# The unread products at norms and router, in rounds of four 32-column fp32 products

**Profile.** One profiled execution on the slowest core, in us unless ns is written; L12 is line 12 of the kernel. 1 busy time (PEld: TensorE's weight loads), 2 busy tenths in 40 slices (PEclk: granted clock), 3 DMA queues, 4 the chain that ended last, 5 costly groups with the idle time before them and its releaser, 6 DMA issues.

```text
span 1784.6 us, 25322 instructions
## 1 busy us (share of the span) xinstructions
PE 1740.4 (98%) x9235; PEld 1472.8 (83%) x9235; DVE 1485.7 (83%) x1503; ACT 1148.2 (64%) x997; POOL 83.4 (5%) x99
## 2 busy tenths in 40 slices
PE   8999999999999989999999999999999999999997
PEld 8987777999999867777888888888888888888886
DVE  7998886544479988868879889898898898988987
ACT  5466664434354667646767777777777777777775
POOL 0200000000002000000010000000000000000000
PEclk9999999999999999999999999999999999999999
DMA  7644546655256445468989999999999999999994
GB/s 258 209 163 143 167 142 218 209 189 186 82 172 197 166 142 166 142 237 311 369 311 367 394 375 381 394 361 390 383 370 395 375 376 395 358 395 379 372 395 173
DMA packets 243720, 499.96 MB, mean 280 GB/s; under 512 B 20608, under 2 KB 53392, under 8 KB 243520
## 3 DMA queue, kind: packets, MB, share of 16 engines
q1 hardware_dynamic: 237648, 479.66, 74.7%
q0 software_dynamic: 6000, 19.34, 3.7%
HBM read 488.96 MB, written 7.88 MB: 278 GB/s over the span
## 4 chain that ended last, share of the span: by engine, by line
PE 78%; DVE 15%; ACT 4%; issue 2%; DMA 0%; SPq 0%; DVEq 0%; ACTq 0%
PE pair L1005 55%; PE aux L1005 20%; DVE lo_ring L1583 5%; PE pair L1498 1%; ACT hi_ring L562 1%; DVE arena L1701 1%; DVE arena L1827 1%; DVE arena L1841 1%; DVE small L1840 0%; DVE arena L1871 0%; PE aux L1475 0%; DVE mrg L1806 0%; DVE arena L1772 0%; DMA raw_ring<-in_w_in 0%; PE aux L1468 0%
## 5 line engine op out<-in xcount | busy, mean ns | idle before, releaser
L1583 DVE TENSOR_TENSOR lo_ring<-raw_ring,hi_ring 128x2048 fp32r<-128x2048 f32 (+1 forms) x275 | 621.3, 2262 | 114.9 <-ACT hi_ring L562 113.4
L562 ACT ACTIVATE hi_ring<-raw_ring 128x2048 fp32r<-128x2048 f32 (+1 forms) x275 | 520.7, 1895 | 239.2 <-PE pair L1005 164.6
L1583 DVE TENSOR_TENSOR lo_ring<-arena,hi_ring 128x2048 fp32r<-128x2048 f32 x183 | 418.3, 2289 | 76.1 <-ACT hi_ring L562 75.5
L1005 PE MATMUL pair<-lo_ring,hT_hi 128*128 128x512 f32 x1152 | 457.5, 397 | 6.1 <-DVE lo_ring L1583 4.4
L1005 PE MATMUL pair<-hi_ring,hT_hi 128*128 128x512 f32 x1152 | 449.1, 390 | 0.0
L1005 PE MATMUL pair<-hi_ring,hT_lo 128*128 128x512 f32 x1152 | 448.8, 390 | 0.0
L562 ACT ACTIVATE hi_ring<-arena 128x2048 fp32r<-128x2048 f32 x183 | 351.1, 1923 | 138.0 <-PE pair L1005 72.8
L1005 PEld LDWEIGHTS pair<-lo_ring,hT_hi 128*128 128x128 f32 x1152 | 216.3, 188 | 56.4 <-DVE lo_ring L1583 6.4
L1005 PEld LDWEIGHTS pair<-hi_ring,hT_hi 128*128 128x128 f32 x1152 | 216.2, 188 | 46.2
L1005 PEld LDWEIGHTS pair<-hi_ring,hT_lo 128*128 128x128 f32 x1152 | 216.5, 188 | 42.2
L1005 PE MATMUL pair<-hT_lo,hi_ring 128*128 128x256 f32 (+1 forms) x848 | 240.3, 283 | 3.5 <-DVE hT_lo L1624 3.5
(11 more groups left out here) (323 smaller groups left out, 1663.2 us busy)
## 6 DMA issues: line engine op xcount, KB each, us to landing
raw_ring<-in_mu SPq DMA_DIRECT2D x222, 512.0 KB, 5.9
arena<-in_mg SPq DMA_DIRECT2D x220, 512.0 KB, 6.1
raw_ring<-in_w_in SPq DMA_DIRECT2D x120, 512.0 KB, 4.4
arena<-in_md SPq DMA_DIRECT2D x114, 512.0 KB, 6.0
raw_ring<-in_md SPq DMA_DIRECT2D x110, 512.0 KB
raw_ring<-in_w_br SPq DMA_DIRECT2D x32, 512.0 KB, 4.4
raw_ring<-in_w_out SPq DMA_DIRECT2D x16, 512.0 KB, 4.7
raw_ring<-in_fg SPq DMA_DIRECT2D x12, 512.0 KB, 6.5
```

The source lines that it names most:

```text
L562: nc.scalar.activation(hi_ring[:, h, 0:cols], raw(slot)[:, 0:cols], ACT.Copy).then_inc(hi_ready, 1)
L1005: ins = pe.matmul(out, l, r, start=first and n == 0, stop=last and n == 2, skip_group_check=True)
L1583: nc.vector.tensor_tensor(lo_ring[:, h, 0:cols], raw(slot)[:, 0:cols], hi_ring[:, h, 0:cols].bitcast(f32), ALU.subtract).then_inc(lo_ready, 1)
```

**Timings so far.**

- median time: 1787.57 us
- span of the profiled execution: 1784.6 us
- profiled execution's PE busy: 1740.4 us (98%)
- DVE busy: 1485.7 us (83%)
- ACT busy: 1148.2 us (64%)
- mean granted TensorE clock: 0.996
- chain that ended last: PE 78%, DVE 15%, ACT 4%, issue 2%

**Computes.**

```python
for layer in range(2):
    h = rms_norm(x, norm_mix[layer])
    x = x + hybrid_mixer(h, w_in[layer], ...)      # pooling, attention, convolution, state-space branches
    h = rms_norm(x, norm_ffn[layer])
    if layer == 0:
        x = x + swiglu(h, w_gate, w_up, w_down)    # dense, 2816 wide
    else:
        x = x + moe_swiglu(h, router, wg, wu, wd)  # top 2 of 8 experts, 3584 wide
return rms_norm(x, final_norm)
```

**Modification.** Each pair of unread whole-array products (128 x 128 weights of the identity in fp32r, 512 columns moving) becomes one round of four products in plain fp32. Each of the four takes 32 columns of the identity as weights, moves the same 256 columns of constants, and writes its own 32 partitions of the same PSUM tensor. An odd count is rounded up, so 5, 2, 4, 8, 10, 6, 2 products become 3, 1, 2, 4, 5, 3, 1 rounds: 29 rounds for 55 products.

```diff
             def keep(count):
 
-                for _ in range(count):
-                    pe.matmul(pairs[CH_INDEX["out0"] % 2][:, 0:512], ident_r[:, :],
-                              ident_r[:, :].unsqueeze(1).broadcast_to([128, 4, 128]), start=True, stop=True)
+                o = CONSTS["cosq"][0]
+                moving = consts[:, o:o + 512].rearrange("p (g n) -> p g n", g=2)[:, :, 0:128]
+                for _ in range((count + 1) // 2):
+                    for c in range(4):
+                        pe.matmul(pairs[CH_INDEX["out0"] % 2][32 * c:32 * c + 32, 0:256],
+                                  C("ident")[:, 32 * c:32 * c + 32], moving, start=True, stop=True)
```

**Predicted.** Where the change acts, TensorE waits for VectorE and ScalarE. Some 12 sites with a few tenths each, mostly absorbed, plus 0.5 to 1 us on the path and nothing from the clock gave 1788.2 us, between 1785.5 and 1796.

**Effect.** The edit hardly moved the run time (+0.15%).

The kernel with the rounds takes 1790.18 us (median of 20 executions, 1787.26 to 1794.76) against 1787.74 us (20 executions, 1786.13 to 1791.40): ratio 1.0015, 95% interval 1.0009 to 1.0022, so 1.6 to 3.9 us slower. The executions of the new kernel spread wider: 13 of 20 are at 1789.5 us or more, before 4 of 20. Their mean granted clock goes with the time: 0.994 to 0.995 in the seven up to 1788.88 us, 0.990 to 0.991 in the five from 1793.19 us on.

The account below looks back on a forecast made before the run.

Parts of the forecast that it names:

- a round costs what two old products cost: At the norms and router: four quarter products go side by side, so a round costs about 0.45 us.
- The rival in which they run one after another: Quarters don't overlap, so rounds hold TensorE some 30 us longer in all: about 1818 us; slower in any way 21%.
- entering and leaving the quartered array and rounding up: About 0.1 us each way; an odd count adds 0.23 us at three sites; 0.5 to 1 us on the path.
- The step that failed: In the norm and router stretches the clock is 1.00; rounds side by side should hold it, nothing to win back.
- The rival named in the forecast: Chip doesn't count such products as work; clock halves around each norm and the router: about 1800 us; slower in any way 21%.

**Why the prediction was right or wrong.**

The forecast was 1788.2 us, within 0.2% likeliest (72%), with a range of 1785.5 to 1796 us. The measured 1790.18 us against 1787.74 lies in the range and within 0.2%. But it is a slowdown of 1.6 to 3.9 us where the forecast was 0.6 us up, and most of it comes by the clock, which the forecast had put at nothing in its sum and left to a rival. That it still ends within 0.2% is in part luck: a fall of the clock was taken to cost some 12 us (a price that was given without its steps), and the one that came costs less and comes in part of the executions.

- That a round costs what two old products cost (0.45 us predicted) held. One more round of eight records adds 0.43 to 0.44 us in the trace, so the four quarters do run side by side. The rival in which they run one after another, at some 1818 us, did not come.
- That entering and leaving the quartered array and rounding up cost 0.5 to 1 us on the path held in size: 0.26, 0.24 and 0.24 us at the three norms, 0.74 us in all. It is all the quartering's. With whole-array plain fp32 products in the same places, counts rounded up as well, the profile shows no such loss (5.95 us over norm 1 against 5.97 before and 6.23 with quarters). A whole product starts 0.23 us behind the real one before it, the first quarter 0.32 us; the real products behind one round start 0.57 us after it, behind one whole product 0.44 us. With the rounds at the norms alone the kernel took 1.3 us more in the mean (ratio 1.0006, interval 0.9998 to 1.0015), which agrees with this but doesn't fix it. The Trainium skill, TensorEngine Tiling (Array Packing), Key Properties, says that changing the tiling mode drains the engine; the 0.1 us more on the way in and the 0.13 us on the way out agree.
- The step that failed is that the rounds, running side by side, hold the clock at 1.00; it was given no price in the sum. The clock fell to 0.50 at the router in the profiled execution, from just before 809 us until after 822 us. Between the router's counting products and the first turning of the first expert's hidden rows that execution fell 6.3 us further behind the one of before; it ended 6.8 us behind.
- The rival named in the forecast, that the chip doesn't count such products as work so that the clock halves at each norm and at the router, was priced at some 12 us. That the clock halves came true, at the router alone, in part of the executions, and not visibly at the norms. With the rounds at the router alone, the seven executions of 1789.66 us or more are 4.5 us above the other five in the mean.

**The main cause** is that products on quarters of the array don't reliably keep TensorE's clock up at the router, where unread products stand in for most of its work. It is shown by three comparisons. With the rounds at the router alone, 7 of 12 executions took 1789.66 us or more, +1.95 us in the mean, and the profile has the clock at 0.50 there. With the rounds at the norms alone, 1 of 11 did, and the clock at the router was 1.00. With whole-array plain fp32 products at the router, the same weights and the same moving table, 1 of 11 did (+0.7 us, interval around none), and the clock was 1.00. With quarters in bfloat16 there, 9 of 11 did (+3.6 us). Leaving the router's unread products out altogether gave 10 of 10 and +4.8 us, so quarters lie between whole products and none. The two halves of the change, +1.3 and +1.95 us, add up to 3.3 us; the whole measured +2.7, within their intervals.

The profile's busy share could not have told this. In the 5 us from the turning of the logits on, TensorE was busy for 4.31 us before, 4.15 with the change, 4.21 with whole plain fp32 products and 4.09 with bfloat16 quarters. With nothing in their place it was 1.57 us. The four busy kernels are nearly alike by that number, and two of them lost the clock. The two that lost it are the two lowest, but less recorded busy time does not explain it by itself: in 5 us of norm 2 TensorE was busy for 3.59 us before and 3.89 us with the rounds at the norms alone, and the clock stayed 1.00 in both. Nor does the smaller busy time of the weight loads (2.84 and 2.57 us with quarters at the router, 3.48 and 3.55 with whole products), which was 2.26 us in that stretch of norm 2. Windows of the kernel before at the router and at norm 2, of the change at the router, and of the rounds at the norms alone at norm 2 (length, busy us of TensorE, its weight loads, VectorE, ScalarE, GpSimd, then granted clock, DMA share, GB/s):

```profile
801.32:806.32 5.00, 4.31 (x24) 3.48 (x25) 3.15 (x17) 3.24 (x3) 0.00 (x0) 1.00 1.03 420
495.50:500.50 5.00, 3.59 (x24) 2.72 (x23) 3.69 (x15) 2.68 (x10) 0.45 (x1) 1.00 0.47 94
...
803.57:808.57 5.00, 4.15 (x60) 2.84 (x64) 3.15 (x18) 3.23 (x3) 0.00 (x0) 1.00 1.03 419
...
498.00:503.00 5.00, 3.89 (x48) 2.26 (x41) 3.36 (x14) 2.43 (x10) 0.53 (x1) 1.00 0.30 45
```

The Trainium skill, TensorE: Matmul & The Clock Gate, Part 1 (What's actually happening), says that the gate goes by how busy TensorE has been recently, and that it has two levels, 1.2 and 2.4 GHz. The levels agree with the 0.50 and 1.00 of the windows. The run with nothing in between agrees with the first part. For quartered products, being recorded as busy did not suffice, and the measurement decides.

Open: why the same kernel falls in one execution and not in the next, and why the low stretch lasted 13 us in the profile of the change and with no unread products at the router, 10 us with the bfloat16 quarters and 3 us with the rounds at the router alone; what about the quartering does it, as it also brings four times as many instructions and weight loads of 32 columns; whether whole-array bfloat16 products would hold the clock; why the clock falls at the router and not at the norms, where rounds fill the waits too; whether plain fp32 has a small cost of its own when it is at all sites (4 of 12 executions at 1789.5 us or more, interval 0.9999 to 1.0016); and whether the quarters cost clock at the norms in rare executions, of which one profile each says nothing.

**What to carry to other kernels.**

Filler work that is to hold TensorE's clock is best issued as whole-array products; four quarter products side by side take the same time and are recorded as just as busy, but held the clock in only part of the executions. Where a change may touch the clock, take ten or more executions and look at their spread and at each one's mean granted clock, since a single profile can fall on either side. Between whole and quartered products, count some 0.1 us to get in and as much to get out, and look whether the wait behind has that much slack; a single round in place of two products had none here.

**What was not expected of the hardware.**

- Quartered products kept TensorE recorded as busy for 4.1 of 5 us and the granted clock still went to 0.50, in bfloat16 (9 of 11 executions at 1789.84 us or more) as in plain fp32 (7 of 12 at 1789.66 or more).
- The low clock outlasted the waits: in the profile of the change it stayed at 0.50 for some 13 us, through 32 whole-array products of the gather, one more round and the first expert's first nine products, with TensorE busy without a gap. With no unread products at the router it stayed low for as long, through the same gather.
